# Query blocks of a sparse-attention pipeline visited evens rising, odds falling

**Trace summary.** The page is one execution under the profiler, slowest core; times in us unless marked ns, Lnnn a source line. Parts: engine busy times, 40 slices in busy tenths (PEclk is TensorE's granted clock), DMA queues, the critical chain, the costliest instruction groups (busy, mean ns, idle before and its releaser), DMA issues.

```text
span 3046.0 us, 53260 instructions; the slowest of 8 cores (3034.6 to 3046.0 us)
## 1 busy us (share of the span) xinstructions
PE 2198.0 (72%) x18192; PEld 1277.8 (42%) x18192; DVE 1831.3 (60%) x3394; ACT 1272.7 (42%) x2217; POOL 94.6 (3%) x128
## 2 busy tenths in 40 slices
PE   0358888877177655577777887737666999999995
PEld 0257777776033322243333444325332444444442
DVE  6123333332366667888888888891443767667666
ACT  0224444443144455577777788836221111111113
POOL 1100000000200000000000000000000000000000
PEclk9779999999589966788888798867777999999997
DMA  3421111110322140000000000003320322233312
GB/s 44 78 55 40 40 40 40 40 40 22 71 69 71 49 67 11 6 6 11 6 6 6 6 7 1 3 1 70 99 82 21 42 35 39 32 42 42 42 21 111
DMA packets 90745, 115.55 MB, mean 38 GB/s; under 512 B 19056, under 2 KB 62192, under 8 KB 90480
## 3 DMA queue, kind: packets, MB, share of 16 engines
q0 software_dynamic: 49184, 40.07, 9.7%
q1 hardware_dynamic: 41296, 72.06, 7.4%
HBM read 131.20 MB, written 20.97 MB: 50 GB/s over the span
## 4 chain that ended last, share of the span: by engine, by line
PE 44%; DVE 34%; issue 8%; DMA 7%; ACT 6%; DVEq 1%; POOL 1%; ACTq 0%; POOLq 0%; SPq 0%
DVE s_msk L723 18%; PE bank L1009 7%; PE bank L1013 7%; PE bank L1058 7%; DMA s_wB<-w_in 5%; PE bank L544 4%; PE bank L906 3%; PE bank L531 2%; PE bank L772 2%; PE bank L776 2%; PE bank L322 2%; DMA s_wA<-w_in 2%; DVE s_st L729 2%; DVE s_st L726 2%; PE bank L753 1%
## 5 line engine op out<-in xcount | busy, mean ns | idle before, releaser
L723 DVE TENSOR_SCALAR_CACHE_REDUCE s_msk<-s_sc,s_st 128x512 bf16<-128x512 f32 (+14 forms) x210 | 548.6, 2612 | 28.3 <-DVE s_st L722 2.8
L1062 DVE SCALAR_TENSOR_TENSOR s_acc<-bank,s_gw_all,s_acc 128x512 f32<-128x512 f32 x512 | 383.7, 749 | 47.8 <-PE bank L1009 0.5
L688 ACT ACTIVATE s_Ab<-bank,s_wabs 128x512 bf16<-128x512 f32 (+1 forms) x576 | 329.7, 682 | 16.1 <-PE bank L674 9.2
L789 ACT ACTIVATE s_Eb<-bank 128x512 bf16<-128x512 f32 x544 | 307.6, 597 | 42.0 <-PE bank L776 22.9
L1017 ACT ACTIVATE s_sgm<-bank 128x512 f32<-128x512 f32 x128 | 76.2, 597 | 558.1 <-PE bank L1009 520.2
L690 PE MATMUL bank<-s_Ab,s_sgd 128*128 128x512 bf16 (+1 forms) x576 | 220.9, 401 | 82.2 <-ACT s_Ab L688 81.2
L1009 PE MATMUL bank<-s_h2T,s_wg 128*128 128x512 bf16 x1024 | 244.7, 382 | 11.7 <-issue 11.7
L1013 PE MATMUL bank<-s_h2T,s_wu 128*128 128x512 bf16 x1024 | 242.3, 379 | 0.0
L1058 PE MATMUL bank<-s_wd,s_hid 128*128 128x512 bf16 x1024 | 235.5, 382 | 8.9 <-ACT s_sgm L1017 7.5
L772 PE MATMUL bank<-s_Mb,s_ident 128*128 128x512 bf16 x544 | 224.0, 412 | 15.5 <-ACT s_Mb L756 15.5
L776 PE MATMUL bank<-s_qTb,s_KT 128*128 128x256 bf16 x1088 | 225.0, 291 | 0.0
(11 more groups left out here) (223 smaller groups left out, 3136.7 us busy)
## 6 DMA issues: line engine op xcount, KB each, us to landing
s_xtA<-x_full SPq DMA_DIRECT2D x32, 512.0 KB, 3.5
s_xtB<-x_own SPq DMA_DIRECT2D x16, 512.0 KB, 4.5
s_wg<-w_gate POOLq DMA_DIRECT2D x16, 512.0 KB, 5.9
s_xob<-x_own SPq DMA_DIRECT2D x16, 512.0 KB, 3.7
s_wu<-w_up POOLq DMA_DIRECT2D x16, 512.0 KB, 7.8
s_wd<-w_down POOLq DMA_DIRECT2D x16, 512.0 KB, 5.2
out<-s_ot SPq DMA_DIRECT2D x16, 512.0 KB, 3.0
s_wB<-w_in POOLq DMA_DIRECT2D x8, 512.0 KB, 5.3
```

What stands on the lines that cost most here:

```text
L688: k.op(act, lambda e: e.activation(A[:, 0:W], pb[:, 0:W], AF.Relu, scale=wabs[:, h:h + 1]), reads=[pb, wabs], writes=[A])
L723: k.op(dve, lambda e: e.tensor_scalar(msk[:, 0:L], sc[:, 0:L], st8[:, 3:4], 0.0, ALU.is_ge, ALU.add, accum_out=st8[:, 4:5]), reads=[sc, st ...
L789: k.op(act, lambda e: e.activation(E[:], plv, AF.Exp, scale=ATT_SCALE), reads=[pl], writes=[E])
L1062: k.op(dve, lambda e, py=py, j=j, half=half, ex=ex: e.scalar_tensor_tensor(acc[:, j, half * 512:(half + 1) * 512], py[:, 0:512], gw_all[:, ...
```

**Timings so far.**

| | us |
|---|---|
| time, median of 2 runs | 3054.59 (3047.23 to 3061.95) |
| profiled execution, its time | 3047.55 |
| its span on the slowest core | 3046.0 |
| TensorE matmul busy | 2198.0 (72%) |
| VectorE busy | 1831.3 (60%) |
| ScalarE busy | 1272.7 (42%) |
| bisection passes (L723), VectorE | 548.6 in 210 passes |
| exponentials (L789), ScalarE | 307.6 in 544 units |
| relu of the indexer (L688), ScalarE | 329.7 in 576 |

**Task.**

```python
rel = jax.nn.relu(jnp.einsum('bqhd,bsd->bqhs', qib, ki))
scores = jnp.einsum('bqhs,bqh->bqs', rel, wib).astype(jnp.float32)
scores = jnp.where(causal[None], scores, -jnp.inf)
_, idx = lax.top_k(scores, topk)
...
logits = jnp.einsum('bqhd,bqkhd->bqhk', qb, k_sel).astype(jnp.float32) * scale
logits = jnp.where(valid[:, :, None, :], logits, -jnp.inf)
p = jax.nn.softmax(logits, axis=-1).astype(v.dtype)
return jnp.einsum('bqhk,bqkhd->bqhd', p, v_sel)
```

**Modification.** The order of the blocks becomes a list: for 16 blocks it is 0, 2, 4, 6, 8, 10, 12, 14, 15, 13, 11, 9, 7, 5, 3, 1. Double buffers are chosen by a block's place in the list, not by its number. The steps and what each function does are the same.

```diff
@@ -610,6 +610,8 @@
 
         def phase_B():
             with ExitStack() as s3:
+                order = list(range(0, nslots, 2)) + list(range(nslots - 1 - (nslots % 2), 0, -2))
+                pos = {j_: p_ for p_, j_ in enumerate(order)}
                 cm2 = [k.sb("cm%d" % i, [128, 256], F32, s3) for i in range(2)]
                 pw2 = k.sb("pw2", [128, NIT + 2], F32, s3)
                 for it in range(NIT + 2):
@@ -638,12 +640,12 @@
                     attnf = k.sb("attnf", [128, 512], F32, s3)
 
                 def loads_a(j):
-                    p = j % 2
+                    p = pos[j] % 2
                     k.dma(sp, qiT2[p][:], qiT_d[j], writes=[qiT2[p]])
                     k.dma(sp, cm2[p][:], cmask_d[:, j, :], writes=[cm2[p]])
 
                 def loads_b(j):
-                    p = j % 2
+                    p = pos[j] % 2
                     k.dma(sp, qT2[p][0:64, :, 0:128], qT_d[j][0:64, :].rearrange("p (a b) -> p a b", a=4), writes=[qT2[p]])
                     k.dma(sp, qT2[p][64:128, :, 128:256], qT_d[j][64:128, :].rearrange("p (a b) -> p a b", a=4),
                           writes=[qT2[p]])
@@ -658,8 +660,8 @@
                          reads=[ident, sgn], writes=[sgd])
 
                 def indexer(j):
-                    sc = scL[j % 2]
-                    qiTs = qiT2[j % 2]
+                    sc = scL[pos[j] % 2]
+                    qiTs = qiT2[pos[j] % 2]
                     L = 256 * (j + 1)
                     nch = (L + 511) // 512
                     for cc in range(nch):
@@ -693,9 +695,9 @@
-                    sc = scL[j % 2]
+                    sc = scL[pos[j] % 2]
-                    cmask = cm2[j % 2]
+                    cmask = cm2[pos[j] % 2]
@@ -759,7 +761,7 @@
-                    qTs = qT2[j % 2]
+                    qTs = qT2[pos[j] % 2]
@@ -809,32 +811,33 @@
                         k.op(dve, lambda e: e.tensor_copy(attnf[:], attn_all[:, j, :]), reads=[attn_all], writes=[attnf])
                         k.dma(sp, dbg["attn"][j], attnf[:], reads=[attnf])
 
-                loads_a(0)
-                loads_b(0)
+                o = order
+                loads_a(o[0])
+                loads_b(o[0])
                 if nslots > 1:
-                    loads_a(1)
-                    loads_b(1)
-                prep(0)
-                indexer(0)
-                thresh(0)
-                mask(0)
+                    loads_a(o[1])
+                    loads_b(o[1])
+                prep(o[0])
+                indexer(o[0])
+                thresh(o[0])
+                mask(o[0])
                 if nslots > 1:
-                    prep(1)
-                    indexer(1)
+                    prep(o[1])
+                    indexer(o[1])
                 for i in range(nslots):
                     if i + 2 < nslots:
-                        prep(i + 2)
+                        prep(o[i + 2])
                     if i + 1 < nslots:
-                        thresh(i + 1)
-                    attention(i)
+                        thresh(o[i + 1])
+                    attention(o[i])
                     if i + 2 < nslots:
-                        loads_a(i + 2)
-                        indexer(i + 2)
+                        loads_a(o[i + 2])
+                        indexer(o[i + 2])
                     if i + 1 < nslots:
-                        mask(i + 1)
-                    finalize(i)
+                        mask(o[i + 1])
+                    finalize(o[i])
                     if i + 2 < nslots:
-                        loads_b(i + 2)
+                        loads_b(o[i + 2])
                 k.barrier()
 
         def phase_B2():
```

**Outcome.** Faster: a run takes 0.86% less time than it did.

The changed kernel takes 3019.14 us (median of 15 runs) against 3046.57 us for the kernel before (median of 14). The ratio is 0.9914, with a 95% interval of 0.9892 to 0.9936: about 26 us less, clear of noise and well under 2%. In some executions, before and after, the cores of one die ran at a lower granted clock and took some per cent longer; the medians include them, the ratios leave them out. The profiled execution took 3020.11 us, its slowest core spans 3018.6 us.

A forecast was written before the change was run, and what follows sets the result against it. VectorE was taken to bound the attention phase; -31 us at the tail and +5 at the head gave -26 us, with 1 to 2 us back for a colder TensorE, so 3029 us, range 3010 to 3045.

The forecast's parts named there:

- What bounds the phase: Attention phase: VectorE bounds it with its bisection in every step, waiting 41.5 us once at the end and 31.4 us in 24 short waits.
- The tail, size: End of the attention phase: last attention is block 1 with 8 units, about 10.5 us in place of 41.5, 31 us removed.
- The head, size: Start of the attention phase: VectorE waits for the scores of block 2, not 1, one half chunk more, 4.8 us added once.
- The middle: Steps between the ends: attention j-2 and scores of j+2 stay hidden beside threshold j; the 31.4 us of mask-loop waits stay.
- The step of threshold 14: Tightest old step, scores stored 4.45 us before the first mask; now beside attention 12, four units less, so it stays hidden.
- the step of threshold 12: Middle of the attention phase: a half chunk of scores for four units less, about 2 us, with more slack.
- The colder TensorE afterwards: Start of the next phase: a colder TensorE gives 1 to 2 us back.
- The way to the other side: Rising steps: TensorE and ScalarE overrun the threshold by 5 us each over seven steps, 35 us come back, time about 3064 us.

**Why the prediction was right.**

The forecast was 3029 us, 0.8% less, in a range of 3010 to 3045; the time is 3019.14 against 3046.57 for the kernel before, 0.86% less by the ratio. The 3029 was worked out from the first median of before, 3054.59 us of two runs; with 14 runs that median is 8 us lower, and the forecast of -26 us then gives 3020.6. That the ratio, too, comes to 26 us is in part luck: its interval runs from 19 to 33 us, and by the profiles the phase lost 28.1 us, since the terms were off by 0.5 to 2 us each. The mechanism held.

**The main cause is the end of the attention phase.** VectorE's bisection bounds the phase, and only the last attention has none to run beside. With block 15 last, VectorE waited 41.5 us for it; with block 1 last it waits 8.4 us. These 33.1 us less, against 5.5 us more at the head, are the gain. That is shown directly: with the old order kept and the attention of block 15 cut to 8 units (its output then incomplete), the wait was 9.8 us and the time fell to a ratio of 0.9889. With a last attention of 36 units, the wait was 24.4 us, on the line between the two.

**What bounds the phase.** The prediction read VectorE as the bound from its few waits, though over the whole span TensorE is busier (72% against 60%). It was right, and inside the phase the busy times say so too: from 1079.4 to 2105.6 us of the kernel before, VectorE was busy for 820.7 us and TensorE for 716.8. Above all, each difference in the phase's length is the difference of VectorE's waits within 0.9 us, in the changed kernel and the four variants. The Trainium skill (Perfetto Trace Analysis, section Optimization Strategy) advises to look, in each regime, for the gaps of the engine that limits it and for what blocks them, and this case agrees: of the 72% nothing was gained, of the one 41.5 us gap 33.1.

**The tail, size.** It was put at 10.5 us: 7.5 us for 8 units at the opening rate of 0.94 us a unit, and 3 us for start and drain. It is 8.4. The units take 5.97 us, because the opening rate doesn't last for all 8, and start and drain take 2.4. ScalarE's timeline of the last attention in the kernel after (L791 is the exponential, one for each unit):

```profile
2073.76 0.60 ACT L791 ACTIVATE s_Eb<-bank 128x512 bf16<-128x512 f32 x1 [1.25 <-PE bank L778]
2074.61 0.60 ACT L791 ACTIVATE s_Eb<-bank 128x512 bf16<-128x512 f32 x1 [0.25 <-PE bank L778]
2075.46 0.60 ACT L791 ACTIVATE s_Eb<-bank 128x512 bf16<-128x512 f32 x1 [0.26 <-PE bank L794]
2076.59 0.60 ACT L791 ACTIVATE s_Eb<-bank 128x512 bf16<-128x512 f32 x1 [0.53 <-PE bank L794]
2077.45 2.28 ACT L791 ACTIVATE s_Eb<-bank 128x512 bf16<-128x512 f32 x4 [0.27 <-PE bank L794]
```

Four units start 0.85 to 1.13 us apart, and the last four take 2.28 us, 0.57 each. TensorE had waited 14.7 us for the threshold before them, and its granted clock was 0.50 from 2060 to 2071 us, the lower of the two levels of 1.2 and 2.4 GHz. Over the slow units (2073.0 to 2077.4 us) it averaged 0.55, over the fast ones (2077.4 to 2081.0) 1.00. The Trainium skill (TensorE: Matmul & The Clock Gate, section What's actually happening) has the clock low after idleness and released by activity, and this trace agrees. The trace of the kernel before has the same in its own attention of block 1, whose 8 units took 6.06 us, from 1121.86 to the end of this row:

```profile
1125.64 2.28 ACT L789 ACTIVATE s_Eb<-bank 128x512 bf16<-128x512 f32 x4 [0.35 <-PE bank L792]
```

So the term could have been read whole, instead of from its first three units.

**The head, size.** One half chunk of scores more was put at 4.8 us and measured 5.5, with the second place of the order changed alone as well as in the full change (5.0 to 10.5 us both times). It was said that VectorE waits for the scores; by the row of the wait it is held one step earlier, by the relus of the second block, which still read the head weights that VectorE is to overwrite. In the kernel after, the wait ended at 1097.15 us and the store of the scores followed at 1097.66.

**The middle.** It was said that attention and scores stay hidden in every step, and they do: VectorE's waits in the mask loop are 30.4 us in the same 24 waits, as against 31.4. Two readings under it were wrong. The step of threshold 14, with ScalarE idle for 4.45 us before the mask, was called the tightest: on the same core the step of threshold 11 had 3.65 us, and on two other cores that of threshold 13 had 0.62 and 0.47. And the step of threshold 12 was to get about 2 us more load beside it, with more slack to take them; its slack before was 4.21 us, not more, and yet it is 5.47 after. The load did grow as was said: 44 units in place of 48, and a half chunk of scores that took 4.1 us. But the first chunk behind the attention took 5.7 us in place of 8.2. On this core TensorE's granted clock had fallen to 0.50 there before the change, about two short waits of 0.69 and 0.75 us behind the attention; after the change it stayed at 1.00. It was 0.59 to 0.65 over that chunk on six of the eight cores before, and 1.00 on two and on all eight after; the idle time ran from 2.8 to 6.7 us before (mean 4.4) and from 3.2 to 5.5 after (mean 4.0). None of this moves the time, since the idle engine is off the path.

**The colder TensorE afterwards.** One to two us were put down for the next phase's start, and nothing of it came. The next phase's first result for the residual (L908, after L911):

```profile
2119.02 0.69 DVE L908 TENSOR_TENSOR s_acc<-bank,s_xob 128x512 f32<-128x512 f32 x1 [3.69 <-PE bank L906]
```

```profile
2094.23 0.69 DVE L911 TENSOR_TENSOR s_acc<-bank,s_xob 128x512 f32<-128x512 f32 x1 [3.85 <-PE bank L909]
```

The first row is of the kernel before, 13.4 us after VectorE's last wait ended; the second of the kernel after, 13.3 us after it. Over the eight cores this stretch is 11.8 to 13.5 us before; after it is 12.4 to 13.4 on six and 15.0 and 16.0 on two. All that follows VectorE's last wait, to the end of the span, has 939.7 us before and 939.1 after in the mean of the eight cores. The terms as measured are -33.1 + 5.5 - 1.0 + 0 us.

**The way to the other side** that was named, an overrun in the rising steps that costs 35 us, doesn't happen in this order. It is no empty fear, however: when short and long blocks truly alternate between the same two ends, the kernel took 3136.49 us, since VectorE then waited 121.9 us more than in the changed kernel (one execution, its eight cores at 3125 to 3135 us). In the changed kernel neighbours differ by two blocks at most, and that is what keeps the middle free; its gain owes nothing to the pairing of the middle steps.

**What to carry to other kernels.**

In a software pipeline over blocks of unequal size, look at what the limiting engine waits for at the two ends, and put small blocks there, the smallest useful ones last; the gain can be read ahead from the one wait at the end of the phase. Keep neighbours in the order nearly equal in size: evens rising and odds falling gives two short ends with steps of two, while real alternation of short and long made steps last as long as the longer side (+116 us here). Even steps of two have little to spare: in an order 0 to 7, 9, 11, 13, 15, 14, 12, 10, 8 ScalarE had no idle time left before the mask of block 13 on three of eight cores, though VectorE's waits in the mask loop did not grow (29.6 and 29.7 us there, against 31.4 with the rising order). When a time is too coarse to tell two theories apart, the limiting engine's wait rows and the phase's length between two fixed events still can: here they added up within 1 us where the interval of the ratio was 4 to 7 us wide on either side.

**What the runs showed of the hardware.**

TensorE's granted clock over the first 10 us of the next phase was not lower after the short last attention. On the slowest core it was 0.56 in the kernel before, behind a stretch of 37 us with 0.97, and 0.74 in the kernel after, behind 8 us with 0.75 (mean clock is the third figure from the end; the stretches are each kernel's last attention and the 10 us behind it). Over all eight cores it was 0.52 to 0.73 before (mean 0.60) and 0.56 to 0.77 after (mean 0.74). Why isn't shown.

```profile
2068.20:2105.50 37.30, 36.17 (x435) 26.31 (x433) 0.00 (x0) 35.38 (x64) 0.00 (x0) 0.97 0.01 2
2107.10:2117.10 10.00, 5.99 (x44) 4.57 (x45) 2.64 (x4) 1.19 (x2) 4.93 (x6) 0.56 0.82 194
```

```profile
2073.00:2081.00 8.00, 6.69 (x56) 4.30 (x54) 0.11 (x1) 5.46 (x10) 0.00 (x0) 0.75 0.00 0
2082.40:2092.40 10.00, 5.74 (x45) 4.31 (x46) 2.62 (x4) 1.20 (x2) 4.93 (x6) 0.74 0.85 169
```

TensorE's granted clock also fell in the middle of dense work, and not on every core with the same instructions. Before the change, behind the attention of block 11 (25.6 us busy of 26.2, clock 0.99), TensorE waited 0.69 and 0.75 us, and its clock was 0.50 from 1733.2 to 1738.0 us; the chunk of scores took 8.2 us. On two of the eight cores, with the same work, it stayed at 1.00 and the chunk took 6.4 us. What decides it isn't shown.
